# A hybrid RG-LRU and Fourier block: elementwise work moved between engines, and the order of the heads and of the second norm changed

## What was changed

GpSimd's squares of the decay go to ScalarE, the y products go to VectorE, and the diagonal matrices of the taps (diag) go from ScalarE to GpSimd. VectorE takes the convolution's results ahead of the second scan, copies two blocks of x_out ahead of the second gate product, and scales both decays after four_out. In the last heads four_out(5) moves into head 6, the convolution of head 7 behind the gates of head 6, the y projection of head 7 into its first half, and half of gate1's first block ahead of the last four_out; the weights of gate1 and of the LRU output are split into halves with other places. The second norm moves behind gate1 on ScalarE and into the merge on VectorE.

```diff
 # TensorE, loop over the heads
+            if h == 7:
+                for b in range(4):
+                    in_y(7, b)
             mod_rest(h, 0)
...
-            elif h < 7:
+            elif h < 6:
                 for b in range(5):
                     conv(h + 1, b)
+            elif h == 6:
+                for b in range(4):
+                    four_out(5, b)
             else:
-                for b in range(4):
-                    gate2(7, b)
+                gate2(7, 0)
+                gate2(7, 1)
             for b in range(5):
                 gates(h, 1, b)
...
-                    else:
-                        four_out(7, b)
+                    elif b % 2 == 0:
+                        gate2(7, 2 + b // 2)
...
+            if h == 6:
+                for b in range(5):
+                    conv(7, b)
...
-            for b in range(4):
-                if h < 7:
+            if h == 7:
+                gate1(0, range(4))
+            if h != 5:
+                for b in range(4):
                     four_out(h, b)
-                else:
-                    in_y(7, b)
             mod_rest(h, 2)
-        gate1(0)
-        gate1(1)
+        gate1(1, range(4))
+        gate1(0, range(4, 8))
+        gate1(1, range(4, 8))
         lru_out(0)
         out_proj(0)
-        gate1(2)
+        gate1(2, range(8))
         lru_out(1)
...
 # TensorE, the sums of the second norm
-                if b >= 2 and dc == 2:
-                    sum2(b - 2)
...
-                if b == 3 and dc == 2:
-                    sum2(2)
+                if b > 0 and dc == (2 if b == 3 else 0):
+                    sum2(b - 1)
...
 # ScalarE
-        def diag(h):
-            if h > 0:
-                e.wait_ge(pe_f, 10 * h)
-            for k in range(4):
-                e.activation(out=dg[:, k, :], in_=identf[:], func=AF.Identity,
-                             scale=vecs[:, V_CW + k * 8 + h:V_CW + k * 8 + h + 1]).then_inc(a_dg, 1)
...
             e.activation(out=aa[d][:], in_=thr[d][:], func=AF.Exp, scale=hv[:, HCS + col:HCS + col + 1],
                          bias=hv[:, HCS + col:HCS + col + 1]).then_inc(a_exp, 1)
+            e.wait_ge(a_exp, 2 * h + d + 1)
+            e.activation(out=thr[d][:], in_=aa[d][:], func=AF.Square).then_inc(a_sqg, 1)
 
         def root_gate(h, d):
-            e.wait_ge(p_sq, 2 * h + d + 1)
+            e.wait_ge(a_sqg, 2 * h + d + 1)
...
-        def gate1(b):
-            for dc in range(8):
-                i = 8 * b + dc
-                if b >= 2 and dc == 2:
-                    norm2(b - 2)
-                if b >= 2 and dc >= 2:
-                    modulate2(b - 2, dc - 2)
+        def gate1(b, dcs):
+            for dc in dcs:
+                i = g1_at(b, dc)
...
             decay(h, 1)
+            if h == 7:
+                gate1(0, range(4))
             root_gate(h, 0)
-            if h + 2 < 8:
-                diag(h + 2)
             root_gate(h, 1)
...
+        for b in range(3):
+            squares2(b)
+            if b < 2:
+                gate1(b + 2, range(8))
+            norm2(b)
+            for k in range(8):
+                modulate2(b, k)
         squares2(3)
...
 # VectorE
+        def y_lru(h):
+            e.wait_ge(v_hs, h + 1)
+            e.wait_ge(a_uy, 4 * h + 4)
+            e.tensor_tensor(out=yv(h), in0=mult[1][:, 0:T].rearrange("p (b t) -> p b t", b=4), in1=yv(h),
+                            op=ALU.mult).then_inc(v_yl, 1)
...
         def merge(b):
             for dc in range(8):
                 i = 8 * b + dc
-                if b == 3 and dc >= 3:
-                    normalise2(2, dc - 3)
+                if b > 0 and dc >= 3:
+                    normalise2(b - 1, dc - 3)
...
             if h > 1:
                 scan(h - 1, 0)
+            mod_rest(h, 0)
+            if h < 6:
+                for b in range(5):
+                    conv_out(h + 1, b)
+            if h == 6:
+                for b in range(4):
+                    four_out(5, b)
             if h > 0:
                 scan(h - 1, 1)
-                mod_rest(h, 0)
-            if h < 7:
-                for b in range(5):
-                    conv_out(h + 1, b)
-            if h > 0:
                 both(h - 1)
+                y_lru(h - 1)
             gate_x(h, 0)
...
             mod_rest(h, 1)
+            for b in range(2):
+                if h < 6:
+                    x_out(h + 2, b)
+                if h == 6:
+                    conv_out(7, b)
             gate_x(h, 1)
-            if h < 6:
-                for b in range(5):
+            for b in range(2, 5):
+                if h < 6:
                     x_out(h + 2, b)
-            scale_x(h, 0)
+                if h == 6:
+                    conv_out(7, b)
             if h == 0:
+                scale_x(0, 0)
...
-            if h < 7:
+            if h != 5:
                 for b in range(4):
                     four_out(h, b)
-                mod_rest(h, 2)
+            mod_rest(h, 2)
             if h > 0:
+                scale_x(h, 0)
                 scale_x(h, 1)
         scan(7, 0)
         scan(7, 1)
         both(7)
+        y_lru(7)
...
 # GpSimd
-        def square(h, d):
-            e.wait_ge(a_exp, 2 * h + d + 1)
-            e.tensor_tensor(out=thr[d][:], in0=aa[d][:], in1=aa[d][:], op=ALU.mult).then_inc(p_sq, 1)
-
-        def y_lru(h):
-            e.wait_ge(v_hs, h + 1)
-            e.wait_ge(a_uy, 4 * h + 4)
-            e.tensor_tensor(out=yv(h), in0=mult[1][:, 0:T].rearrange("p (b t) -> p b t", b=4), in1=yv(h),
-                            op=ALU.mult).then_inc(p_yl, 1)
+        def diag(h):
+            if h == 0:
+                e.wait_ge(d_id, 16)
+                e.wait_ge(d_vec, 16)
+            else:
+                e.wait_ge(pe_f, 10 * h)
+            for k in range(4):
+                e.tensor_scalar(out=dg[:, k, :], in0=identf[:], scalar1=vecs[:, V_CW + k * 8 + h:V_CW + k * 8 + h + 1],
+                                scalar2=None, op0=ALU.mult).then_inc(p_dg, 1)
```

More of the change, by code:

```diff
@@ L34 @@
 MODS = ((0, 0, 1), (1, 1, 1), (1, 1, 1), (1, 1, 1), (1, 1, 1), (1, 1, 1), (0, 0, 0), (0, 0, 0))
+G1S = (0, 1, 4, 5, 6, 7, 2, 3)
 W1B = (0, 1, 4, 5)
@@ L168, in build_program @@
     umid = at("umid", [128, 4], BF16, o + 2112)
-    wg1 = at("wg1_s", [128, 8, 8, 128], BF16, R2)
-    wlru = at("wlru_s", [128, 8, 8, 128], BF16, R2 + 16 * KB)
+    wg1 = [at("wg1_s%d" % i, [128, 4, 8, 128], BF16, R2 + (16 - 8 * i) * KB) for i in range(2)]
+    wlru = [at("wlru_s%d" % i, [128, 4, 8, 128], BF16, R2 + (24 - 24 * i) * KB) for i in range(2)]
     g1 = [at("g1%d" % i, [128, 8, 512], BF16, R2 + (32 + 8 * i) * KB) for i in range(2)]
@@ L227, in build_program @@
     pe_p, pe_q, pe_ny, a_p, a_ny, v_yf = sem("pe_p"), sem("pe_q"), sem("pe_ny"), sem("a_p"), sem("a_ny"), sem("v_yf")
-    pe_f, v_f, a_dg = sem("pe_f"), sem("v_f"), sem("a_dg")
-    pe_g, a_g, a_exp, p_sq, a_mult = sem("pe_g"), sem("a_g"), sem("a_exp"), sem("p_sq"), sem("a_mult")
-    v_t1, v_bt, v_h, v_hs, p_yl = sem("v_t1"), sem("v_bt"), sem("v_h"), sem("v_hs"), sem("p_yl")
+    pe_f, v_f, p_dg = sem("pe_f"), sem("v_f"), sem("p_dg")
+    pe_g, a_g, a_exp, a_sqg, a_mult = (
+        sem("pe_g"), sem("a_g"), sem("a_exp"), sem("a_sqg"), sem("a_mult"))
+    v_t1, v_bt, v_h, v_hs, v_yl = sem("v_t1"), sem("v_bt"), sem("v_h"), sem("v_hs"), sem("v_yl")
     pe_g2, a_g2, pe_fo, v_t2 = sem("pe_g2"), sem("a_g2"), sem("pe_fo"), sem("v_t2")
@@ L262, in build_program, with g1_at @@
     piece_mod(0, 2)
-    for h in range(1, 7):
+    for h in range(1, 8):
         piece4("uy", h - 1)
+        if h == 7:
+            piece4("uy", 7)
         piece_mod(h, 0)
+        if h == 6:
+            piece4("fo", 5)
         piece4("g2", h)
         piece_mod(h, 1)
-        piece4("fo", h)
+        if h != 5:
+            piece4("fo", h)
         piece_mod(h, 2)
[L270 to L273, removed]
     assert mods_before(7, 2) == 16
+    def g1_at(b, dc):
+        return 8 * (dc // 4) + 4 * b + dc % 4 if b < 2 else 8 * b + dc
     def yv(h):
@@ L311, in sp_prog @@
             if b == 0:
-                e.wait_ge(p_yl, 8)
+                e.wait_ge(v_yl, 8)
                 e.dma_start(out=pos2[:], in_=pos_d).then_inc(d_pos2, 16)
@@ L405, in conv @@
             if b == 0:
-                e.wait_ge(a_dg, 4 * (h + 1))
+                e.wait_ge(p_dg, 4 * (h + 1))
                 e.wait_ge(p_zero, 4)
@@ L489, in in_y @@
         def in_y(h, b):
-            if b == 0:
+            if b == 0 and h < 7:
                 e.wait_ge(d_wy, 16 * (h + 1))
+            if b == 0 and h == 7:
+                e.wait_ge(d_wx, 16 * 9)
+            w = wx if h == 7 else wy
             bank = bank_for("uy", 4 * h + b)
             for k in range(8):
-                ins = e.matmul(bank[:], lhsT=wy[:, k, :], rhs=hT[:, b, k, :], start=k == 0, stop=k == 7)
+                ins = e.matmul(bank[:], lhsT=w[:, k, :], rhs=hT[:, b, k, :], start=k == 0, stop=k == 7)
```

(114 more changed lines are left out.)

## The program it belongs to

```python
def rglru_coeffs(xc, w_a, b_a, w_x, b_x, lam):      # per head of 128 channels, two directions
    r = sigmoid(xh @ w_a + b_a);  i = sigmoid(xh @ w_x + b_x)
    log_a = -LRU_C * r * softplus(-lam)
    a = exp(log_a)
    mult = sqrt(-expm1(2.0 * log_a))                # the root of 1 - a*a
    return a, mult * (i * xc)

# 8 heads: xc = depthwise_conv(ux), 4 taps; one linear scan per direction, the two are added
y_a = (y_lru * gelu(uy)) @ w_lru_out
y_b = fourier_mix(uf) @ w_f_out
g = sigmoid(ug)
merged = g[..., :D_MODEL] * y_a + g[..., D_MODEL:] * y_b
x = x + gt1 * (merged @ w_out)
x = x + gt2 * sq_relu_mlp(modulate(rms_norm(x, g_mlp), sh2, sc2), w1, w2)
out = rms_norm(x, g_final)
```

## Where the time went without the edit

| what | value |
|---|---|
| measured time, median of 3 runs (lowest to highest) | 1121.05 us (1105.55 to 1158.94) |
| the profiled execution's own time | 1104.31 us |
| its span on the slowest core | 1102.8 us |
| TensorE (PE) busy | 995.6 us, 90% |
| VectorE (DVE) busy | 545.0 us, 49% |
| ScalarE (ACT) busy | 478.1 us, 43% |
| GpSimd (POOL) busy | 200.6 us, 18% |
| TensorE's share of the chain that ended last | 84% |

### One profiled run, no edit

How to read it: one execution, slowest core, us unless ns; L and a number is a source line. 1 busy time by engine, 2 the same in 40 slices (tenths; PEclk the granted TensorE clock), 3 DMA queues, 4 the chain that set the end, 5 groups by cost and what they waited for, 6 DMA issues and landing times.

```text
span 1102.8 us, 14328 instructions; the slowest of 8 cores (1100.7 to 1102.8 us)
## 1 busy us (share of the span) xinstructions
PE 995.6 (90%) x4892; PEld 450.8 (41%) x4892; DVE 545.0 (49%) x680; ACT 478.1 (43%) x690; POOL 200.6 (18%) x154
## 2 busy tenths in 40 slices
PE   1579999998998968699889999999999999999995
PEld 0324444444444423244334444444444444444442
DVE  5488545687688766616555753123312331223123
ACT  3475563868787786622442444102310232023201
POOL 1000110633643453425304001000000000000000
PEclk9779999999999998899999999999999999999998
DMA  9973103345435211884255797940120012001201
GB/s 223 193 202 123 29 7 52 63 63 75 64 59 90 39 24 15 125 188 153 77 152 79 163 196 125 200 80 26 51 77 1 11 66 77 1 0 77 78 1 76
DMA packets 21495, 93.81 MB, mean 85 GB/s; under 512 B 2481, under 2 KB 5169, under 8 KB 13874
## 3 DMA queue, kind: packets, MB, share of 16 engines
q0 software_dynamic: 12960, 45.09, 26.1%
q1 hardware_dynamic: 8466, 47.81, 12.5%
HBM read 121.20 MB, written 16.78 MB: 125 GB/s over the span
## 4 chain that ended last, share of the span: by engine, by line
PE 84%; DVE 5%; issue 4%; DMA 4%; ACT 3%; POOL 1%; DVEq 0%; SPq 0%; ACTq 0%; POOLq 0%
PE bank L589 20%; PE bank L574 20%; PE bank L400 6%; PE bank L494 5%; PE bank L549 5%; PE bank L478 5%; PE bank L520 5%; PE bank L536 4%; PE bank L463 3%; DMA wma<-wma 3%; PE bank L383 3%; PE bank L412 2%; PE bank L445 1%; PE bank L486 1%; PE bank L438 1%
## 5 line engine op out<-in xcount | busy, mean ns | idle before, releaser
L574 PE MATMUL bank<-hT,w_s 128*128 128x512 bf16 x1024 | 222.3, 379 | 0.0
L589 PE MATMUL bank<-hid,w_s 128*128 128x512 bf16 x1024 | 221.7, 379 | 0.0
L574 PEld LDWEIGHTS bank<-hT,w_s 128*128 128x128 bf16 x1024 | 100.2, 98 | 122.2 <-issue 2.3
L589 PEld LDWEIGHTS bank<-hid,w_s 128*128 128x128 bf16 x1024 | 100.2, 98 | 120.8
L859 ACT ACTIVATE hid<-bank 128x512 bf16<-128x512 f32 x128 | 76.4, 597 | 133.2 <-PE bank L574 133.1
L1194 DVE TENSOR_TENSOR hid<-hid 128x512 bf16<-128x512 bf16 x128 | 53.6, 425 | 141.4 <-ACT hid L859 141.3
L1387 POOL TENSOR_TENSOR thr<-aa 128x2304 f32<-128x2304 f32 x16 | 65.8, 4115 | 38.3 <-ACT aa L787 38.3
L494 PE MATMUL bank<-hT,wy 128*128 128x512 bf16 x256 | 62.9, 392 | 9.0 <-ACT yt L810 8.8
L400 PE MATMUL bank<-hT,wx 128*128 128x512 bf16 x256 | 60.2, 387 | 7.5 <-DVE uxp L1071 7.5
L520 PE MATMUL bank<-hT,wg_s 128*128 128x512 bf16 x256 | 59.6, 394 | 6.8 <-ACT g L825 6.8
L478 PE MATMUL bank<-hT,wg_s 128*128 128x512 bf16 x256 | 61.4, 386 | 4.1 <-ACT g2b L805 2.7
(11 more groups left out here) (149 smaller groups left out, 1249.8 us busy)
## 6 DMA issues: line engine op xcount, KB each, us to landing
w_s<-w POOLq DMA_DIRECT2D x16, 1024.0 KB, 22.3
xb<-x SPq DMA_DIRECT2D x8, 1024.0 KB, 12.1
wmb_s<-wmb POOLq DMA_DIRECT2D x16, 512.0 KB, 6.4
xp<-x SPq DMA_DIRECT2D x8, 1024.0 KB, 9.7
x_scr<-xp SPq DMA_DIRECT2D x8, 1024.0 KB, 8.6
wma<-wma POOLq DMA_DIRECT2D x4, 1024.0 KB, 20.4
x2a<-x_scr SPq DMA_DIRECT2D x4, 1024.0 KB, 7.0
x2b<-x_scr SPq DMA_DIRECT2D x4, 1024.0 KB, 9.8
```

Of the source, the lines that this page charges most:

```text
L574: ins = e.matmul(banks[W1B[i % 4]][:], lhsT=w1[:, ff, k, :], rhs=hT[:, b, k, :], start=k == 0, stop=k == 7)
L589: ins = e.matmul(banks[W2B[i % 3]][:], lhsT=w2[:, j, f, :], rhs=hid[:, f, :], start=f == 0, stop=f == 31)
```

## Timing with the edit

The kernel now needs 1.3% less time.

The changed kernel took 1089.45 us (median, 1088.67 to 1091.94). Its ratio to the kernel before is 0.9865, 95% interval 0.9846 to 0.9884: about 15 us faster, inside the range, but little more than half of the 25 us by which the forecast lay under the profiled 1104 us. Some executions of either kernel fall into a state with a lower clock on one die and a longer time, and the ratio leaves them out, which is why it is not 1089.45 over the 1121.05 us that stand above for the kernel before. The profiled execution has a span of 1088.2 us, 14.6 us under the 1102.8 us of before.

The account below looks back on a forecast made before the run. TensorE bounds the kernel, busy for 995.6 of 1102.8 us. Gains of 17 + 6 + 5 = 28 us, less about 3 for new collisions, take the profiled 1104 us to 1079 us, range 1062 to 1102.

Parts of the forecast that it names:

- granted 6 us: Heads 1 to 5: of 18 us of smaller TensorE waits about 6 come back, as the first square delays the second gates.
- 37 us of work, less 12 for the diagonals that leave: ScalarE in the heads: 16 squares taken over at 2.31 us each add 37 us, while 12 us of diagonals leave.
- strongest way to the other side: Heads: ScalarE becomes pace-maker, squares add about 4 us to each of six heads, eating the tail's gains; ends near 1110 us.
- expected 17 us: Tail of the head loop: 17 us of TensorE's idle time and lost clock come back around the two holes.
- two holes of TensorE: TensorE stood 8.26 us near 406 us before four_out(6) and 8.82 us near 447 us before in_y(7), with low clock after.
- new waits of 2 to 4 us: Tail of the head loop: TensorE waits of 2 to 4 us remain, so only 17 us come back there.
- expected 5 us: Merge: gate1 waits 6.8 us for ScalarE, held by the second norm; moving the norm behind gate1 returns about 5 us.
- 3 us for new collisions: Whole kernel: about 3 us taken off the 28 us of summed gains for new collisions.

## Afterwards

### Why the prediction was right in direction and too large

**The main cause of the outcome.** The largest part of the 15 us, 9.6 us, was won in the heads, because there VectorE's new order and the squares' move from GpSimd to ScalarE work together. It was 15 and not 25 because the same squares, on ScalarE, cost 8.7 us in the last head, and the first output projection lost 7.6 us waiting for x. From the second to the sixth convolution (four heads) TensorE took 154.9 us before and 145.4 after. With the old order of VectorE in heads 1 to 4 and the moves kept, it took 154.1; with the new order and squares and diagonals on their old engines, 164.0, and with the squares alone back on GpSimd, 162.0. The moves without the order give 0.8 us, the order without the squares' move costs 7 to 9, both together give 9.6. The reason is visible in the durations: in the new order GpSimd's square of the first decay starts 0.56 us ahead of VectorE's second scan, which then takes 8.27 us in place of 4.97, and the second square meets the second gate product, 5.12 us in place of 2.55. The Trainium skill, "SBUF — State Buffer", section "SBUF: two separate sides", says that VectorE and GpSimd share one port pair as an exclusive lock: whichever starts first holds it for its whole instruction and the other blocks, VectorE among others with two SBUF inputs against a GpSimd instruction that reads SBUF. The traces agree: the scan, started 3.46 us before a square's end, was 3.3 us longer. One product in the run with the squares alone back doesn't fit the rule by its recorded start: it began 0.81 us ahead of a square and took 7.30 us for 2.55 all the same.

**The heads: granted 6 us, won 9.6 in four heads.** The prediction took the new order as the source of the gain and the squares on ScalarE (37 us of work, less 12 for the diagonals that leave) as a pure cost. The waits for the convolution's results, for x_out and for four_out did fall as it read them (12.6 us with the old order, 3.5 with the new, in the same 150 us). But it priced the move of the squares only by ScalarE's time and not by what it takes away from VectorE's path, so the term came out too small. Its strongest way to the other side, ScalarE as the pace-maker of the heads, didn't happen: a head took 36.3 us, and 38.7 before.

**The last two heads: expected 17 us, won about 6. This is the step that failed most.** The prediction read two holes of TensorE rightly, 8.26 us ahead of four_out in head 6 and 8.82 us ahead of the y projection of head 7, expected them back with their low clock, and said that new waits of 2 to 4 us would remain. From the sixth convolution to head 7 TensorE won 6.1 us; in the trace its waits for four_out (12.4 us before) are gone, but no run put four_out back alone. From the first gates of head 7 to the first LRU output it won nothing (69.9 us before, 70.5 after). There ScalarE's new squares, 2.12 us each, stand between the exponentials and the tanh on which TensorE's banks wait. TensorE waits 3.49, 4.02 and 1.47 us, 9.0 us in place of the 2 to 4, and after the first two it runs mostly at 1.2 GHz (granted clock 0.55 and 0.56; 8 matmuls in 3.39 us for 1.89, 16 in 6.42 for 3.61), which costs 4.3 us more. With only these two squares put back on GpSimd, the stretch from the second gates to the LRU output fell from 50.6 to 41.9 us, and the ratio to the kernel before from 0.9865 to 0.9785 (the time from 1089.45 to 1084.69 us, as a part of the gain was lost again behind it). By the waits and the clock: (3.49 - 1.27) + (4.02 - 1.80) + (3.39 - 1.89) + (6.42 - 3.61) = 8.75 us, the 8.7 us measured. The step that failed is thus the term of 17 us: the prediction had put the squares' cost on the heads, where none showed, and left it out of the last head, where nothing hid it.

**The merge: expected 5 us, won 7.5, and lost 7.6 at a place not named.** Moving the second norm behind gate1 worked, as far as the trace tells without a run that moves it back: gate1's wait for ScalarE in the merge fell from 6.8 to 0.4 us, and the stretch from gate1 of the third block to the MLP from 126.0 to 118.5 us. But the first output projection took 21.6 us in place of 13.9, as its residual waited for x. x is loaded only after the last y product. That product ended 2.5 us earlier than before (on the slowest cores the load was issued at 469.0 and 471.5 us), but the projection began 15 us earlier, and x became usable 3 us later, as 26.9 us passed from the load's issue to GpSimd's first use of x in place of 21.1. With x left out of the first block the projection took 14.4 us, the MLP began 5.9 us earlier, and the ratio was 0.979 (1084.93 us), so most of that time was really lost to x. The prediction allowed 3 us for new collisions and named no load whose start the change hardly moves. How much of that longer time comes from the LRU's and output projection's weights, loaded at the same time, wasn't tried.

**A small one.** With four_out(5) out of head 5, TensorE comes earlier to a product whose weights are still on the way: 2.3 to 3.8 us of wait on the eight cores, seen in the trace and not tested.

**The sum.** Heads 9.6, last two heads 5.6, merge 7.5, less 7.6 for x and 1.0 ahead of the heads, is 14.1 us, against 14.6 by the spans. The forecast of 25 had 17 for the last two heads, and no loss for x beyond its 3 us for collisions.

### What to carry to other kernels

An order of one engine and the place of the work beside it are one choice: before moving an instruction of VectorE, look at what GpSimd runs at the new moment, and test both parts together as well as each alone. Work that is hidden in the steady loop isn't hidden in the last pass, where less filling is left: price a move there on its own, with the low clock behind each hole. When a stage comes earlier, list the loads that it needs and what releases each; one that hangs on an unmoved event takes the lead back.

### What the runs showed of the hardware that was not expected

```profile
L1405 POOL TENSOR_SCALAR dg<-identf_s,vecs x32: 592/1494/5304, 19.4 to 354.1; 128x128 bf16<-128x128 f32 x32
```

- The square of 128x2304 numbers takes 2.12 us on ScalarE and 4.06 in the median on GpSimd, and on ScalarE no table load stands between the exponential and it.
